# Twelve norms of a transformer kernel: sums, roots and reciprocals on four groups of tokens

## The diff under test

Each sum tile becomes four matmuls with 32 columns of the ones: group g takes a quarter of the tokens (68, 64, or for 258 columns 64) and writes its sums on partitions 32g to 32g+31 of one bank, at the same columns. Root and reciprocal then run on a quarter of the columns. Four matmuls of 32 rows each, one for each row group, sum the 32 equal copies (the root carries a factor for that) onto all 128 partitions, each into columns of a bank of its own (4 to 7), and the scaling reads the four banks as one operand. Banks and waits of a few small products are moved out of the way: they use bank 3 in place of 4, 5 or 7, and the first pair's gate product waits until the small product has been read.

```diff
-        bank = [ctx.enter_context(nc.psum_tensor(f"bank{i}", [P, 512], F32)) for i in range(8)]
+        banks = ctx.enter_context(nc.psum_tensor("banks", [P, 8, 512], F32))
+        bank = [banks[:, i, :] for i in range(8)]
+        def spread_of(cols):
+            return banks[:, 4:8, SPREAD_AT:SPREAD_AT + width(cols)]
...
         def sum_tile(pe, name, j, tiles, cols, static_j=None, where=7):
...
-            mm = nc.tensor.matmul(bank[where][:, cols[0]:cols[1]], ones, sq[:, slot, cols[0]:cols[1]],
-                                  start=first, stop=last)
+            n_t = width(cols)
+            for g in range(GROUPS):
+                at = cols[0] + g * n_t
+                mm = nc.tensor.matmul(bank[where][ROW * g:ROW * (g + 1), 0:n_t], ones[:, 0:ROW], sq[:, slot, at:at + n_t],
+                                      start=first, stop=last)
             mm.then_inc(sq_used, 1)
+
+        def spread_pe(pe, name):
+            pe.wait_ge(inverse_done, root_no[name])
+            n_t = SPANS[name][1] - SPANS[name][0]
+            n_t //= GROUPS
+            src = rstd2 if name == "lat_kv" else rstd
+            for g in range(GROUPS):
+                r = slice(ROW * g, ROW * (g + 1))
+                mm = nc.tensor.matmul(bank[4 + g][:, SPREAD_AT:SPREAD_AT + n_t], ones[r, :], src[r, 0:n_t], start=True, stop=True)
+            mm.then_inc(spread_done, 1)
...
-            nc.scalar.activation(dst[:, cols[0]:cols[1]], bank[where][:, cols[0]:cols[1]], ACT.Sqrt,
-                                 bias=eps[e], scale=1.0 / count).then_inc(root_done, 1)
+            n_t = width(cols)
+            nc.scalar.activation(dst[:, 0:n_t], bank[where][:, 0:n_t], ACT.Sqrt,
+                                 bias=eps[e], scale=float(ROW * ROW) / count).then_inc(root_done, 1)
...
             dve.wait_ge(root_done, root_no[name])
-            st(nc.vector.reciprocal(dst[:, cols[0]:cols[1]], src[:, cols[0]:cols[1]]))
-            st.settle()
+            nc.vector.reciprocal(dst[:, 0:width(cols)], src[:, 0:width(cols)]).then_inc(inverse_done, 1)
+            dve.wait_ge(spread_done, root_no[name])
...
-                    nc.vector.scalar_tensor_tensor(m[:, j, cols[0]:cols[1]], h[:, j, cols[0]:cols[1]], gain[:, j:j + 1],
-                                                   rstd[:, cols[0]:cols[1]], ALU.mult, ALU.mult).then_inc(xt_ready, 1)
+                    nc.vector.scalar_tensor_tensor(grouped(m[:, j, cols[0]:cols[1]]), grouped(h[:, j, cols[0]:cols[1]]),
+                                                   gain[:, j:j + 1], spread_of(cols), ALU.mult, ALU.mult).then_inc(xt_ready, 1)
...
+                    if f < 2 and isinstance(p, int) and p == 0:
+                        pe.wait_ge((z_known, kr_ready)[f], 1)
...
                 for k in range(KT):
+                    if j == KT - 1 and k == KT // 2:
+                        spread_pe(pe, "lat_q")
...
+            pe.wait_ge(lat_t, QL)
+            spread_pe(pe, "lat_kv")
             pe.wait_ge(kr_seen, 1)
...
             sums_pe(pe, "pre0", KT, FULL)
+            spread_pe(pe, "pre0")
```

More of the change, by code:

```diff
@@ L32 @@
 CHUNK = 8 * P
+GROUPS, ROW = 4, 32
+SPREAD_AT = 256
 NEG = -1e30
@@ L53, in tables @@
     t["rms_eps"] = np.full((P, 1), RMS_EPS)
-    t["ln_eps"] = np.full((P, 1), LN_EPS)
+    t["rms_eps_row"] = np.full((P, 1), RMS_EPS * ROW * ROW)
+    t["ln_eps_row"] = np.full((P, 1), LN_EPS * ROW * ROW)
     def rot(dim, copies):
@@ L225, in build @@
         ident, ones, head_ones = tb("ident"), tb("ones"), tb("head_ones")
-        eps = {"rms": tb("rms_eps"), "ln": tb("ln_eps")}
+        eps = {"rms": tb("rms_eps"), "rms_row": tb("rms_eps_row"), "ln_row": tb("ln_eps_row")}
         tokens_in = [sem("tokens_in_0"), sem("tokens_in_1")]
@@ L236, in build @@
         sq_ready, sq_used = sem("sq_ready"), sem("sq_used")
-        sum_done, root_done = sem("sum_done"), sem("root_done")
+        sum_done, root_done, inverse_done, spread_done = (sem(n) for n in ("sum_done", "root_done", "inverse_done", "spread_done"))
         h_ready, m_ready = sem("h_ready"), sem("m_ready")
@@ L393, in _ @@
             sp.wait_ge(stored, KT // 2 * 16)
+        FULL, TAIL, LAST = (0, T), (META - 4, T), (META, T)
+        SPANS = {"pre0": FULL, "post0": FULL, "pre1": FULL, "post1": FULL, "pre2": FULL, "post2": TAIL, "pre3": TAIL, "post3": LAST,
+                 "lat_q": LAST, "lat_kv": LAST, "var1": LAST, "var2": LAST}
         REDUCE = ([(f"pre{i}", KT) if k % 2 == 0 else (f"post{i}", KT) for i in range(4) for k in (0, 1)]
@@ L403, in build, with width, grouped @@
         H_AFTER = {"post0": 8, "post1": 16, "post2": 24, "post3": 32, "ln1": 40, "ln2": 48}
+        def width(cols):
+            return (cols[1] - cols[0]) // GROUPS
+        def grouped(ap):
+            return ap.rearrange("p (g t) -> p g t", g=GROUPS)
+        def spread_of(cols):
+            return banks[:, 4:8, SPREAD_AT:SPREAD_AT + width(cols)]
         def square(act, src, name, j, cols):
@@ L426, in build, with rms_root, invert_root @@
         PRIMES = ["pre0", "post0", "post1", "post2", "post3", "lat_q", "var1", "var2"]
-        def rms_root(act, name, count, cols, dst, where=7, e="rms"):
+        def rms_root(act, name, count, cols, dst, where=7, e="rms_row"):
             act.wait_ge(sq_used, sq0[name] + dict(REDUCE)[name])
-            nc.scalar.activation(dst[:, cols[0]:cols[1]], bank[where][:, cols[0]:cols[1]], ACT.Sqrt,
-                                 bias=eps[e], scale=1.0 / count).then_inc(root_done, 1)
-        def invert_root(dve, st, name, cols, src, dst):
+            n_t = width(cols)
+            nc.scalar.activation(dst[:, 0:n_t], bank[where][:, 0:n_t], ACT.Sqrt,
+                                 bias=eps[e], scale=float(ROW * ROW) / count).then_inc(root_done, 1)
+        def invert_root(dve, name, cols, src, dst):
             dve.wait_ge(root_done, root_no[name])
-            st(nc.vector.reciprocal(dst[:, cols[0]:cols[1]], src[:, cols[0]:cols[1]]))
-            st.settle()
+            nc.vector.reciprocal(dst[:, 0:width(cols)], src[:, 0:width(cols)]).then_inc(inverse_done, 1)
+            dve.wait_ge(spread_done, root_no[name])
         def pre_norm_act(act, name, cols, h_base, between=None):
@@ L448, in pre_norm_act, with sums_pe @@
                 between()
-            rms_root(act, name, D, cols, root)
+            rms_root(act, name, D, cols, root, where=3)
             x_split_act(act, m, cols, KT * int(name[3]), (xt_ready, KT * int(name[3])))
-        def sums_pe(pe, name, tiles, cols, where=7):
+        def sums_pe(pe, name, tiles, cols, where=3):
             for j in range(tiles):
@@ L466, in pre_norm_dve @@
         def pre_norm_dve(dve, st, name, gain, cols):
-            invert_root(dve, st, name, cols, root, rstd)
+            invert_root(dve, name, cols, root, rstd)
             base = KT * int(name[3])
@@ L483, in post_norm_dve @@
                     marks.append(st(nc.vector.scalar_tensor_tensor(
-                        m[:, j, c0:c1], m[:, j, c0:c1], gain[:, j:j + 1], rstd[:, c0:c1], ALU.mult, ALU.mult)))
+                        grouped(m[:, j, c0:c1]), grouped(m[:, j, c0:c1]), gain[:, j:j + 1], spread_of(cols), ALU.mult, ALU.mult)))
                 if 2 <= j < KT + 2:
@@ L674, in ln_dve @@
                                         ALU.subtract).then_inc(m_ready, 1)
-            invert_root(dve, st, f"var{n_ln}", (c0, c1), root, rstd)
+            invert_root(dve, f"var{n_ln}", (c0, c1), root, rstd)
             dve.wait_ge(m_ready, MB_LN[n_ln] + KT)
@@ L679, in ln_dve @@
                 if j < KT:
-                    nc.vector.scalar_tensor_tensor(m[:, j, c0:c1], m[:, j, c0:c1], pr("ln_g")[:, g0 + j:g0 + j + 1],
-                                                   rstd[:, c0:c1], ALU.mult, ALU.mult).then_inc(ln_scaled, 1)
+                    nc.vector.scalar_tensor_tensor(grouped(m[:, j, c0:c1]), grouped(m[:, j, c0:c1]),
+                                                   pr("ln_g")[:, g0 + j:g0 + j + 1], spread_of((c0, c1)),
+                                                   ALU.mult, ALU.mult).then_inc(ln_scaled, 1)
                 if j >= 2 and n_ln == 1:
@@ L695, in ln_act @@
                 square(act, m[:, j, c0:c1], f"var{n_ln}", j, (c0, c1))
-            rms_root(act, f"var{n_ln}", D, (c0, c1), root, e="ln")
+            rms_root(act, f"var{n_ln}", D, (c0, c1), root, where=3, e="ln_row")
             g0 = (n_ln - 1) * KT
@@ L1335, in project @@
                     if which == 3:
-                        wait(pe, dn["gate"], d)
+                        pe.wait_ge(dn["gate"], d) if d else pe.wait_ge(dn["raw"], 2)
                     elif d >= 2:
                         pe.wait_ge(dn["conv"], 3 * (d - 2) + which + 1)
-                    elif d == 1 and which == 0:
-                        pe.wait_ge(dn["raw"], 2)
                     feature(d, which)
@@ L1389, in prepare @@
                 mm.then_inc(dn["kt"], 1)
-            small_pe(pe, "w_beta_a", bank[4][:, 0:T], 64)
```

(48 more changed lines are left out.)

## The computation

```python
def rmsnorm(x, g):                       # pre0..pre3, post0..post3, lat_q, lat_kv
    y = x * lax.rsqrt(jnp.mean(x * x, axis=-1, keepdims=True) + EPS)
    return y * g

def layer_norm(x, g, b):                 # var1, var2
    mu = jnp.mean(x, axis=-1, keepdims=True)
    var = jnp.mean(jnp.square(x - mu), axis=-1, keepdims=True)
    return (x - mu) * lax.rsqrt(var + LN_EPS) * g + b

# first block                            # second block
a = rmsnorm(h, norm_mix_pre[i])          # c_q, c_kv, k_rope, gate = split(x @ w_in)
h = h + rmsnorm(mixer(a), post_mix[i])   # q = rms_norm(c_q) @ w_uq; kv = rms_norm(c_kv) @ w_ukv
f = conv_ffn(rmsnorm(h, ffn_pre[i]))     # x = layer_norm(ALPHA * x + y, g, b)
h = h + rmsnorm(f, ffn_post[i])
```

## Baseline

| | before |
|---|---|
| time, median of 3 | 1306.91 us (1306.11 to 1307.09) |
| the profiled execution | 1306.81 us, span 1304.4 us |
| granted TensorE clock, share of full | 0.958 |
| TensorE matmul busy | 1198.2 us (92%) |
| VectorE busy | 885.0 us (68%) |
| ScalarE busy | 714.1 us (55%) |
| chain of waits by engine | PE 87%, DVE 7%, ACT 4%, issue 1% |
| DMA | 160.22 MB, mean 123 GB/s |

### One profiled run, no edit

How to read it: one execution, slowest core, us unless ns; L and a number is a source line. 1 busy time by engine, 2 the same in 40 slices (tenths; PEclk the granted TensorE clock), 3 DMA queues, 4 the chain that set the end, 5 groups by cost and what they waited for, 6 DMA issues and landing times.

```text
span 1304.4 us, 25965 instructions
## 1 busy us (share of the span) xinstructions
PE 1198.2 (92%) x9285; PEld 1120.2 (86%) x9285; DVE 885.0 (68%) x1676; ACT 714.1 (55%) x1478; POOL 71.2 (5%) x70
## 2 busy tenths in 40 slices
PE   5599997899999799988998889999978999799996
PEld 5588886899999699977996789999978999699995
DVE  4888875677764586866444468785456787768874
ACT  6477765566654368565224456665444555555543
POOL 0300000012100000002000001220000000000000
PEclk9799999899999899988997999999989999999999
DMA  6233324255555244530000426656634444334430
GB/s 240 93 108 118 120 90 129 66 177 176 174 165 166 88 160 152 157 122 2 2 2 1 129 66 190 181 170 185 177 107 123 137 128 135 129 122 141 141 113 33
DMA packets 49969, 160.22 MB, mean 123 GB/s; under 512 B 5488, under 2 KB 8432, under 8 KB 49776
## 3 DMA queue, kind: packets, MB, share of 16 engines
q1 hardware_dynamic: 49904, 159.35, 39.0%
HBM read 158.28 MB, written 1.05 MB: 122 GB/s over the span
## 4 chain that ended last, share of the span: by engine, by line
PE 87%; DVE 7%; ACT 4%; issue 1%; DMA 0%; SPq 0%; ACTq 0%; DVEq 0%
PE bank L360 23%; PE bank L362 21%; PE bank L361 21%; PE bank L418 4%; PE bank L1417 2%; PE bank L1425 2%; PE bank L862 2%; DVE rstd L435 2%; PE bank L842 1%; PE bank L827 1%; ACT w_hi L341 1%; DVE w_lo L346 1%; PE bank L1433 1%; PE bank L824 1%; DVE q_n L1091 1%
## 5 line engine op out<-in xcount | busy, mean ns | idle before, releaser
L360 PE MATMUL bank<-x_hi,w_hi 128*128 128x272 f32 (+2 forms) x1624 | 483.5, 298 | 44.5 <-DVE x_lo L463 28.8
L346 DVE TENSOR_TENSOR w_lo<-raw,w_hi 128x1024 fp32r<-128x1024 f32 (+5 forms) x332 | 370.6, 1122 | 214.2 <-ACT w_hi L341 213.5
L361 PE MATMUL bank<-x_lo,w_hi 128*128 128x272 f32 (+2 forms) x1624 | 468.4, 288 | 0.0
L362 PE MATMUL bank<-x_hi,w_lo 128*128 128x272 f32 (+2 forms) x1624 | 468.4, 288 | 0.0
L341 ACT ACTIVATE w_hi<-raw 128x1024 fp32r<-128x1024 f32 (+5 forms) x332 | 314.3, 955 | 95.3 <-PE bank L362 88.5
L360 PEld LDWEIGHTS bank<-x_hi,w_hi 128*128 128x128 f32 x1624 | 310.4, 191 | 64.5 <-issue 41.3
L361 PEld LDWEIGHTS bank<-x_lo,w_hi 128*128 128x128 f32 x1624 | 312.1, 192 | 0.2
L362 PEld LDWEIGHTS bank<-x_hi,w_lo 128*128 128x128 f32 x1624 | 311.6, 192 | 0.0
L360 PE MATMUL bank<-hid_hi,w_hi 128*128 128x272 f32 (+1 forms) x352 | 102.5, 291 | 0.0
L362 PE MATMUL bank<-hid_hi,w_lo 128*128 128x272 f32 (+1 forms) x352 | 100.5, 286 | 0.0
L361 PE MATMUL bank<-hid_lo,w_hi 128*128 128x272 f32 (+1 forms) x352 | 100.0, 284 | 0.0
(11 more groups left out here) (285 smaller groups left out, 1851.3 us busy)
## 6 DMA issues: line engine op xcount, KB each, us to landing
raw<-w_up SPq DMA_DIRECT2D x88, 512.0 KB, 3.9
raw<-w_attn SPq DMA_DIRECT2D x32, 512.0 KB, 4.6
raw<-w_dn SPq DMA_DIRECT2D x32, 512.0 KB, 4.3
raw<-w_moba SPq DMA_DIRECT2D x32, 512.0 KB, 3.9
raw<-w_down SPq DMA_DIRECT2D x32, 384.0 KB, 3.2
raw<-w_down SPq DMA_DIRECT2D x32, 320.0 KB, 3.2
raw<-w_mla SPq DMA_DIRECT2D x16, 384.0 KB, 3.3
raw<-w_attn_out SPq DMA_DIRECT2D x8, 512.0 KB, 4.3
```

Of the source, the lines that this page charges most:

```text
L346: nc.vector.tensor_tensor(w_lo[:, q, 0:wd], raw[:, q, 0:wd], w_hi[:, q, 0:wd].bitcast(F32), ALU.subtract).then_inc(lo_done, 1)
L360: nc.tensor.matmul(dst, hi, src[0][:, k, c0:c1], start=first, stop=False)
L361: nc.tensor.matmul(dst, hi, src[1][:, k, c0:c1], start=False, stop=False)
L362: return nc.tensor.matmul(dst, lo, src[0][:, k, c0:c1], start=False, stop=last)
```

## Timing with the edit

The kernel now needs 1.3% less time.

| | after |
|---|---|
| time, median of 4 | 1289.16 us (1288.19 to 1290.42) |
| before, in the same comparison | 1306.51 us |
| ratio after to before | 0.9873, 95% interval 0.9861 to 0.9884 |
| the profiled execution | 1288.19 us, span 1285.7 us |
| granted TensorE clock | 0.953 |

The account below looks back on a forecast made before the run. The prediction took each norm as a serial stretch of sum, root, reciprocal and scaling, nearly all on the path. 13.7 + 1.7 - 9.9 = 5.5 us off gave 1301.4 us, with 8 chances in 10 for 1292 to 1312.

Parts of the forecast that it names:

- the two terms that were worked out from durations: In eleven norms: shorter reciprocals and roots save 13.7 and 1.7 us; the spread before the first scaling adds 9.9 us.
- The chain shows eleven reciprocals of twelve: Reciprocal and root of each norm, on a quarter of the columns: about 13.7 and 1.7 us less over eleven norms.
- The spread costs 0.9 us: Between reciprocal and first scaling: four matmuls and two handovers, row groups hardly overlapping, add 0.9 us, eleven times 9.9 us.
- Little of the sums shows: Sums in four pieces: little shows where VectorE or ScalarE paces; forty between projection tiles use TensorE's time; taken as zero.
- The strongest way to the other side: Sum tiles: no overlap, shape switches cost 0.25 us per tile, 14.5 us more, about 1316 us; slower given 0.22.

## Looking back

### Why the prediction was wrong

The direction was right, and so were the two terms that were worked out from durations. The size missed because the sums were entered at zero.

**Main cause of the measured 17.3 us.** Root and reciprocal on a quarter of the columns give the most: with them alone put back on all columns the changed kernel took 1307.5 us instead of 1289.2, 18.4 us more. The spread takes back half of that: without it the kernel took 1280.4 us, 8.7 us less. The cheaper sums in four column groups give the rest: with the sums of the pre-norms and variances alone whole again it took 1297.2 us, 8.1 us more. Taken from the 1306.5 us before, 18.4 and 8.1 less and 8.7 more is 1288.7, against 1289.2 measured. The terms were each measured with the other parts changed, so they need not add exactly, the 8.1 is good to a microsecond or two, and the moved banks and waits were not tested by themselves. Of the 11.8 us that the forecast missed, the sums are 8 to 9, the spread 1.2, and 1.5 to 2.5 stay open.

**"The chain shows eleven reciprocals of twelve; 1.2 us less each, 13.7 us, and 1.7 us for the roots."** Right. The reciprocal went from 1.75 to 0.55 us on 64 columns and from 1.85 to 0.57 on 68, the root from about 0.48 to 0.31. With both put back on all columns, the profiled execution was 16.9 us over that of the changed kernel, which is twelve norms at 1.4 us, so eleven are 15.5, against the 15.4 of the forecast. The twelfth, of the latent stage's last two tiles, lies off the chain before the change and was no part of the gain; but in the changed kernel TensorE stands behind it for the spread, and its wide reciprocal made TensorE wait 1.16 us. The medians differ by 18.4 us, and the 1.5 us on top of 16.9 stay open.

**"The spread costs 0.9 us, eleven times, 9.9 us."** Right within 1.2 us. The gap from reciprocal to scaling went from 0.04 to 0.83 us in the last norm, and all spreads were worth 8.7. What a spread costs hangs on the clock: its eight matmul instructions took 0.70 us in the last norm at a granted clock of 0.50, and 0.45 us in the latent stage at full clock.

**"Little of the sums shows where VectorE or ScalarE paces them; the forty between projection tiles decide; I take zero."** This is the step that failed, in its first half: the sums that the forecast left to the pace of VectorE and ScalarE were paced by TensorE, and making them cheaper was worth 8 to 9 us of the 11.8 us that the forecast missed. The second half holds. The forty between projections are worth nothing, as entered: with them whole again the kernel took 1289.1 us, 0.1 less. A whole sum occupied about as much of TensorE's time there as four overlapping pieces and their start: 0.68 us both times from the last matmul before the sum to the second behind it. But behind a post-norm VectorE did not pace the sums. TensorE did, and the rows of the kernel before said so. This is the windows view of that stretch (stretch, its us, then busy us and count for PE, PEld, DVE, ACT, POOL, then the granted clock, DMA share and GB/s), with the end of the stretch in the timeline:

```profile
223.00:231.41 8.41, 6.81 (x16) 4.86 (x16) 4.99 (x14) 3.93 (x9) 0.00 (x0) 0.59 0.02 9
```

```profile
228.98 0.43 ACT L409 ACTIVATE sq<-h 128x272 f32<-128x272 f32 x1 [0.48 <-PE bank L418]
230.82 0.49 ACT L430 ACTIVATE root<-bank,tab 128x272 f32<-128x272 f32 x1 [1.42 <-PE bank L418]
```

TensorE is busy 6.81 us with eight tiles, 0.85 us a tile, with a granted clock of 0.59 between its two levels of 1.2 and 2.4 GHz, where the last norm needs 3.72 us at full clock. VectorE offered a tile every 0.76 us, so tiles queued, and the last square found TensorE behind: from its end (229.41) to the root (230.82) it took 1.41 us. In the changed kernel a tile takes 0.40 us in a row even at a granted clock of 0.50, and the queue is gone. The prediction quoted the 6.8 us from the chain of waits and read it as the pace of VectorE or ScalarE, although the chain names the engine that held it: TensorE, with sixteen matmuls in one unbroken piece.

The last norm was of the same kind, although the prediction quoted its 3.72 us as another engine's pace. The chain names TensorE for all sixteen matmuls there too, and at full clock: a whole tile took 0.46 us, and ScalarE waited for TensorE to free a buffer before its later squares, so its eight squares took 3.40 us where they take 2.76 in the changed kernel. The piece of the chain, in the kernel before (start us, us held, engine, tile, line, count):

```profile
1291.76 3.73 PE bank L418 x16
```

The two kernels can be compared stretch by stretch, from the start of the first square to the start of the root, in the six norms where TensorE has only sums (us):

| | before | changed | less | whole sums in the changed kernel |
|---|---|---|---|---|
| first norm | 9.98 | 7.49 | 2.49 | 10.41 |
| behind the first post-norm | 7.32 | 5.51 | 1.81 | 6.27 |
| behind the second | 7.51 | 5.51 | 2.00 | 6.33 |
| behind the third | 6.26 | 5.34 | 0.92 | 6.09 |
| first variance | 4.23 | 3.35 | 0.88 | 5.92 |
| last norm (second variance) | 4.22 | 3.20 | 1.02 | 4.23 |
| sum | 39.52 | 30.40 | 9.12 | 39.25 |

So the sums are worth about 9 us between the two kernels, as the run with whole sums had it in total. Its parts differ, which shows that the agreement of the totals is partly chance: in its first norm 1.6 us are a transfer that landed later, and in its first variance the granted clock fell to 0.50, where it stood at 1.00 in the kernel before. In the first norm before the change the sixteen matmuls took 6.35 us, nearly as slow as those at half clock, though the profile shows a granted clock of 1.00 there; that stays open. TensorE also started 0.5 us later there than in the changed kernel, so not all of the 2.49 is the sums'.

The cheaper tile is the work of the column groups. With the same small matmuls all aimed at one group, from the second tile of each norm on, a tile took 0.63 us between products in place of 0.32, and the kernel 1307.8 us, 18.6 more, which is all of the gain and a little beyond. The Trainium skill, TensorEngine Tiling (Array Packing), under Tiling Modes, says that different tiles can execute weight loads and matmuls in parallel; the trace agrees, with 0.32 against 0.63 us.

**"The strongest way to the other side: the pieces do not overlap and each switch of shape costs TensorE, 1316 us."** It did not come, but its first half, the missing overlap, is what the run with all pieces in one column group shows: without overlap the change ended at 1307.8 us, no gain at all. A cost of the switch is small if there is one: the first small matmul starts 0.20 us after the last product matmul, where the whole one started 0.13 us after it. The same page of the Trainium skill says under Tiling Modes that a change of mode drains TensorE; these 0.07 us are the most that the two timelines leave for it ahead of a sum.

**An interaction that the sum did not have.** In the changed kernel with the sums of pre-norms and variances alone whole, the sixteen matmuls behind the first post-norm took 5.76 us, against 6.81 in the kernel before. The windows view, with the same columns as above, first of the kernel before, then of that run:

```profile
223.00:229.00 6.00, 5.02 (x11) 3.81 (x12) 4.99 (x14) 3.03 (x8) 0.00 (x0) 0.50 0.03 12
229.00:230.00 1.00, 1.00 (x4) 0.73 (x4) 0.00 (x0) 0.41 (x1) 0.00 (x0) 0.59 0.00 0
```

```profile
222.00:226.00 4.00, 3.37 (x8) 2.51 (x9) 4.00 (x12) 2.20 (x6) 0.00 (x0) 0.50 0.06 24
226.00:227.00 1.00, 1.00 (x5) 0.83 (x4) 0.62 (x2) 0.73 (x2) 0.00 (x0) 0.82 0.00 0
```

In both the granted clock is at its lower level when the sums begin, and it comes back while they run: about 5.8 us after their start at 223.98 in the one, about 3.7 us after their start at 222.63 in the other (estimates from the shares 0.59 and 0.82). Before these sums TensorE had been idle for 5.42 us in the one; in the other it had run a spread and then been idle for 2.25 us. That this is why the clock came back sooner was not tested by itself.

### What to carry to other kernels

Where the chain names an engine for a long unbroken piece, take that engine as the one that paces it, and check: compare its time per tile with the period of its supplier, at the clock granted in that stretch and not at full clock. Splitting a small reduction over the column groups of TensorE paid here where TensorE had only that to do; between large products it bought nothing. Spreading the result back costs a round trip, 0.8 us here at half clock, so it pays only where what it shortens (1.4 us of root and reciprocal) lies on the path every time.

### What the runs showed of the hardware

- Eight float32 matmul instructions of 64 columns with 32 columns of weights take 0.32 us in four column groups and 0.63 us in one, at full clock; one whole sum tile of 256 columns takes 0.46 us in a row of eight.
- The same sum tile in a row takes 0.85 us whole on 272 columns where the granted clock was mostly 0.50, and 0.40 us in four column groups at 0.50.
- A float32 reciprocal on VectorE costs by the column down to small sizes: 1.85 us on 272, 1.75 on 256, 0.57 on 68, 0.55 on 64, 0.17 on 3. ScalarE's root has a large fixed part: 0.49 us on 272 columns, 0.47 on 256, 0.31 on 64.
- VectorE reads the factors from four banks of PSUM as one operand as fast as from SBUF: eight tiles in 3.22 us against 3.25.
